# Attention stage: rotary heads two query tiles at a time, and another order of turns, scores and values

### Which function is being tuned?

```python
def window_sink_gqa(q, k, v, sinks):          # A: 8 heads, band of 2 chunks
    ...
    sc = jnp.einsum('bncvgd,bnlvd->bnvgcl', qc, kb).astype(jnp.float32) * (HEAD_DIM ** -0.5)
    ...
    m = jnp.maximum(jnp.max(sc, axis=-1, keepdims=True), sink)
    p = jnp.exp(sc - m)
    p = p / (jnp.sum(p, axis=-1, keepdims=True) + jnp.exp(sink - m))
    o = jnp.einsum('bnvgcl,bnlvd->bncvgd', p.astype(v.dtype), vb)
...
def chunk_relbias_attention(q, k, v, rel_bias):   # B: 8 heads, band of 9 chunks
    ...
    sc = jnp.einsum('bnchd,bnlhd->bnhcl', qc, kb).astype(jnp.float32) * (HEAD_DIM ** -0.5) + bias
    ...
    p = jax.nn.softmax(sc, axis=-1)
    o = jnp.einsum('bnhcl,bnlhd->bnchd', p.astype(v.dtype), vb)
```

### What does the change do?

The rotary heads are taken two tiles at a time: a step covers tiles i and i+1 of a pair of heads, with four lanes of scores, maxima and exponentials, one copy per tile of both heads' turned probabilities, and one copy, one turn group and one division for the two outputs. In every step TensorE now does all turns of s-2, then the output's turn of s-4, then the scores of s, then the values of s-3. A third bank takes the turned fifth blocks of both heads of a B tile, and the turned output in its other half. VectorE copies and divides ahead of the maxima; the exponentials wait for the turns of the step before theirs. The fetches of SyncE and their wait are the same text. Cut to its core; `N_PAIR` is 4, `NT` 16, `A_WIN` 2, `B_WIN` 5:

```diff
-    UNITS_ALL = [(J, i) for J in range(len(JOBS)) for i in range(NT)]
-    NB = len(UNITS_ALL)
+    STEPS = ([(J, (i,)) for J in range(N_PAIR) for i in range(NT)]
+             + [(J, (i, i + 1)) for J in range(N_PAIR, 2 * N_PAIR) for i in range(0, NT, 2)])
+    NS = len(STEPS)
...
+    def units(s):
+        return s if s <= A0 else A0 + 2 * (s - A0)
+
...
+    def columns(s, j, w):
+
+        full = win(s) * P
+        return slice(j * A_FULL + full - w, j * A_FULL + full)
+
...
+    def pieces(s):
+
+        if is_a(s):
+            return [(j, [(j, x, y) for x in range(2) for y in range(tiles(s, j))]) for j in range(2)]
+        near, last = min(tiles(s, 0), 4), [(0, x, 4) for x in range(2) if tiles(s, 0) > 4]
+        return [(j, part) for j, part in ((0, [(0, 0, y) for y in range(near)]),
+                                          (1, [(0, 1, y) for y in range(near)]), (2, last)) if part]
+
...
+    def fillings(s, j):
+
+        return uses[j][min(max(s, 0), NS)]
 
...
-        turned = [room.bank(f"turned{j}") for j in range(2)]
+        turned = [room.bank(f"turned{j}") for j in range(3)]
         sum_o = room.bank("sum_o")
-        o_turned = room.bank("o_turned")
+        o_turned = turned[2][:, 2 * P:4 * P]
...
+        def copy(engine, instruction, s, j, part):
+
+            after(engine, s_o, 2 * units(s - 1) if s >= 1 else 0)
+            engine.wait_ge(s_t[j], fillings(s, j) + 1)
+            if j == 2:
+                after(engine, s_ot, s - 1)
+            heads, n = sorted({x for _, x, _ in part}), len(part) * P
+            unit, _, y = part[0]
+            w = n // len(heads)
+            at = unit * A_FULL + y * P
+            instruction(turned_sb[:, s % 2, heads[0]:heads[-1] + 1, at:at + w],
+                        turned[j][:, 0:n].rearrange("p (h c) -> p h c", h=len(heads))).then_inc(s_copied[j], 1)
...
-                for step in range(NB + 4):
+                for step in range(NS + 4):
                     if step >= 4:
                         copy_o(step - 4)
-                    if 2 <= step < NB + 2:
-                        copy(act, copied, step - 2, 0, 0)
-                    if 1 <= step < NB + 1:
-                        exp(step - 1, 0)
-                    if 2 <= step < NB + 2:
-                        copy(act, copied, step - 2, 1, 0)
-                    if 1 <= step < NB + 1:
-                        exp(step - 1, 1)
-                    J, late = divmod(step, NT)
-                    if late == 7 and 1 <= J < 2 * N_PAIR:
-                        store(J - 1)
-                    if step == NB - HT + 6:
+                    for lane in range(4):
+                        if 1 <= step < NS + 1 and lane < len(lanes(step - 1)):
+                            exp(step - 1, *lanes(step - 1)[lane])
+                        if 2 <= step < NS + 2 and lane == 0:
+                            copy(act, copied, step - 2, *pieces(step - 2)[0])
...
+                    after(dve, s_exp, 2 * units(s - 1) if s >= 1 else 0)
...
-                for step in range(NB + 5):
-                    if step >= 5:
-                        divide(step - 5)
-                    if 2 <= step < NB + 2:
-                        copy(dve, dve.tensor_copy, step - 2, 0, 1)
-                    if step < NB:
-                        maxima(step, 0)
-                        maxima(step, 1)
-                    if 2 <= step < NB + 2:
-                        copy(dve, dve.tensor_copy, step - 2, 1, 1)
+                for step in range(NS + 4):
+                    if 2 <= step < NS + 2:
+                        for j, part in pieces(step - 2)[1:]:
+                            copy(dve, dve.tensor_copy, step - 2, j, part)
+                    if step >= 4:
+                        divide(step - 4)
+                    if step < NS:
+                        for lane in lanes(step):
+                            maxima(step, *lane)
...
+                    after(pe, s_max, 2 * units(s))
+                    for j, i in enumerate(tokens):
+                        w, end = width(s, j), (i + 1) * P
+                        halves = [(0, w, j * BANK)] if w <= BANK else [(0, w // 2, 0), (w // 2, w, BANK)]
+                        for a, b, bank in halves:
+                            for n, (qp, kp) in enumerate(((0, 0), (0, 1), (1, 0))):
+                                for x in range(2):
+                                    rows = slice(x * HD, (x + 1) * HD)
+                                    last = pe.matmul(sum_s[x][:, bank:bank + b - a],
+                                                     first.q[Q % Q_RING][qp][rows, i % BT * P:(i % BT + 1) * P],
+                                                     first.k[kp][rows, end - w + a:end - w + b],
+                                                     start=n == 0, stop=n == 2)
+                                    if n == 2 and b == w:
+                                        last.then_inc(s_s, 1)
+
...
+                def turn(s):
+
+                    if s == 0:
+                        pe.wait_ge(s_ident, 2)
+                    for b, part in pieces(s):
+                        j, x, _ = part[-1]
+                        pe.wait_ge(s_exp, 2 * (units(s) + j) + x + 1)
+                        after(pe, s_copied[b], fillings(s, b))
+                        if b == 2:
+                            after(pe, s_out, s - 2)
+                        for z, (j, x, y) in enumerate(part):
+                            at = columns(s, j, tiles(s, j) * P).start + y * P
+                            last = pe.transpose(turned[b][:, z * P:(z + 1) * P], probs(s, x, slice(at, at + P)),
+                                                ident[:, :])
+                        last.then_inc(s_t[b], 1)
+
+                def values(s):
+
+                    J, tokens = STEPS[s]
+                    for b in range(3):
+                        after(pe, s_copied[b], fillings(s + 1, b))
+                    after(pe, s_o_sb, s)
+                    for j, i in enumerate(tokens):
+                        w = tiles(s, j)
+                        for y in range(w):
+                            tile = i + 1 - w + y
+                            v_at = v_t[(J * N_BLK + tile // BT) % V_RING]
+                            at = j * A_FULL + y * P
                             for x in range(2):
...
+                                last = pe.matmul(sum_o[x * HD:(x + 1) * HD, j * P:(j + 1) * P],
+                                                 v_at[:, 0 if is_a(s) else x, tile % BT, :],
+                                                 turned_sb[:, s % 2, x, at:at + P],
+                                                 start=y == 0, stop=y == w - 1)
+                                if y == w - 1:
+                                    last.then_inc(s_o, 1)
+
+                def turn_out(s):
+                    pe.wait_ge(s_o_sb, s + 1)
+                    after(pe, s_out, s)
+                    after(pe, s_copied[2], fillings(s + 2, 2))
+                    for j in range(len(STEPS[s][1])):
+                        last = pe.transpose(o_turned[:, j * P:(j + 1) * P], o_sb[:, s % 2, j * P:(j + 1) * P],
+                                            ident[:, :])
+                    last.then_inc(s_ot, 1)
+
+                for step in range(NS + 4):
+                    if 2 <= step < NS + 2:
+                        turn(step - 2)
                     if step >= 4:
                         turn_out(step - 4)
-                    if 3 <= step < NB + 3:
+                    if step < NS:
+                        score(step)
+                    if 3 <= step < NS + 3:
                         values(step - 3)
-                    if step == NB:
+                    if step == NS:
                         norm.start_pe(pe)
                 after(pe, s_max, 2 * NB)
-                idle_turns(pe, sum_s[NB % 2], ident, 30)
+                idle_turns(pe, sum_s[0], ident, 30)
 
 
 def over_pairs(engine, pairs, body):
...
```

More of the change, by code:

```diff
@@ L1116, in stage_attention @@
     JOBS = [("b", x) for x in range(N_PAIR)] + [("a", x) for x in range(N_PAIR)]
-    UNITS_ALL = [(J, i) for J in range(len(JOBS)) for i in range(NT)]
-    NB = len(UNITS_ALL)
+    STEPS = ([(J, (i,)) for J in range(N_PAIR) for i in range(NT)]
+             + [(J, (i, i + 1)) for J in range(N_PAIR, 2 * N_PAIR) for i in range(0, NT, 2)])
+    NS = len(STEPS)
+    NB = len(JOBS) * NT
     N_QUARTER = len(JOBS) * N_BLK
@@ L1121, in stage_attention, with is_a, job_end, lanes @@
     A_FULL = A_WIN * P
[L1123 to L1155, removed]
+    def is_a(s):
+        return s >= A0
+    def units(s):
+        return s if s <= A0 else A0 + 2 * (s - A0)
+    def job_end(J):
+        return NT * (J + 1) if J < N_PAIR else A0 + NT // 2 * (J + 1 - N_PAIR)
+    def lanes(s):
+        return [(j, x) for j in range(len(STEPS[s][1])) for x in range(2)]
+    def win(s):
+        return A_WIN if is_a(s) else B_WIN
+    def tiles(s, j):
```

(190 more changed lines are left out.)

### What did one profiled run look like?

How to read it: one execution, slowest core, us unless ns; L and a number is a source line. 1 busy time by engine, 2 the same in 40 slices (tenths; PEclk the granted TensorE clock), 3 DMA queues, 4 the chain that set the end, 5 groups by cost and what they waited for, 6 DMA issues and landing times.

```text
span 2798.5 us, 41169 instructions
## 1 busy us (share of the span) xinstructions
PE 2741.3 (98%) x14774; PEld 2249.8 (80%) x14774; DVE 1555.9 (56%) x2465; ACT 1091.2 (39%) x2229; POOL 1087.0 (39%) x882
## 2 busy tenths in 40 slices
PE   9999999999999999999998999999999999999998
PEld 9888888777766788888886888887888887888876
DVE  3356664567676332333336666668766666654364
ACT  6434333377787223333325333334333332222342
POOL 7644454301011112311216555455655453552252
PEclk9999999999999999999999999999999999999999
DMA  8657868534366334022326333335333236544454
GB/s 280 235 179 254 267 210 272 172 125 140 115 184 216 135 132 173 32 89 80 91 64 225 113 98 102 98 99 199 120 110 98 90 110 213 219 145 148 139 171 136
DMA packets 260112, 425.45 MB, mean 152 GB/s; under 512 B 18256, under 2 KB 157520, under 8 KB 258896
## 3 DMA queue, kind: packets, MB, share of 16 engines
q1 hardware_dynamic: 222512, 355.29, 38.5%
q10 hardware_dynamic: 37408, 67.65, 7.8%
HBM read 282.35 MB, written 135.27 MB: 149 GB/s over the span
## 4 chain that ended last, share of the span: by engine, by line
PE 55%; DVE 2%; DMA 1%; POOL 1%; ACT 1%; issue 0%; SPq 0%; POOLq 0%; ACTq 0%; DVEq 0%
PE gu_acc L51 10%; PE gu_acc L52 10%; PE gu_acc L53 10%; PE down_acc L51 4%; PE down_acc L53 4%; PE down_acc L52 4%; PE cross_sum_o L51 2%; PE cross_sum_s L51 2%; PE cross_sum_s L53 2%; PE cross_sum_o L53 2%; PE cross_sum_o L52 2%; PE cross_sum_s L52 2%; PE cross_turned L2185 0%; PE cross_turned L1903 0%; DMA gu_t<-t_d 0%
## 5 line engine op out<-in xcount | busy, mean ns | idle before, releaser
L51 PE MATMUL gu_acc<-gu_t,shared_m 128*128 128x512 f32 x704 | 276.0, 392 | 5.0 <-DVE gu_t L2507 5.0
L52 PE MATMUL gu_acc<-gu_t,shared_m 128*128 128x512 f32 x704 | 275.0, 391 | 0.0
L53 PE MATMUL gu_acc<-gu_t,shared_m 128*128 128x512 f32 x704 | 274.9, 391 | 0.0
L350 POOL TENSOR_TENSOR front_wq_lo<-front_wq_raw,front_wq_hi 128x1024 fp32r<-128x1024 f32 x72 | 178.9, 2486 | 201.9 <-ACT front_wq_hi L346 201.7
L2450 ACT ACTIVATE shared_m<-kept_x 128x512 fp32r<-128x512 f32 x175 | 109.4, 628 | 210.8 <-PE gu_acc L53 187.8
L51 PEld LDWEIGHTS gu_acc<-gu_t,shared_m 128*128 128x128 f32 x704 | 132.8, 189 | 35.6 <-issue 4.7
L53 PEld LDWEIGHTS gu_acc<-gu_t,shared_m 128*128 128x128 f32 x704 | 132.7, 189 | 27.8
L52 PEld LDWEIGHTS gu_acc<-gu_t,shared_m 128*128 128x128 f32 x704 | 132.9, 189 | 27.3
L346 ACT ACTIVATE front_wq_hi<-front_wq_raw 128x1024 fp32r<-128x1024 f32 x72 | 76.2, 1058 | 187.0 <-PE qkv_acc L53 100.7
L51 PE MATMUL gu_acc<-shared_m 128*128 128x512 f32 x352 | 138.0, 392 | 2.9 <-POOL shared_m L2423 2.5
L53 PE MATMUL gu_acc<-shared_m 128*128 128x512 f32 x352 | 137.6, 391 | 0.0
(11 more groups left out here) (353 smaller groups left out, 7653.1 us busy)
## 6 DMA issues: line engine op xcount, KB each, us to landing
front_wq_raw<-in_w_in ACTq DMA_DIRECT2D x69, 512.0 KB, 4.0
head_h<-qk_d SPq DMA_DIRECT2D x48, 512.0 KB, 4.6
ahead_w_even<-in_w_gate SPq DMA_DIRECT2D x44, 512.0 KB, 4.5
kept_x<-in_w_up SPq DMA_DIRECT2D x44, 512.0 KB, 4.3
a_d<-gu_a_mix SPq DMA_DIRECT2D x88, 256.0 KB, 3.2
a_d<-gu_a SPq DMA_DIRECT2D x66, 256.0 KB, 4.2
kept_x<-in_w_down SPq DMA_DIRECT2D x56, 256.0 KB, 4.7
shared_m<-a_d SPq DMA_DIRECT2D x19, 704.0 KB, 4.2
```

The costliest lines, as they stand in the source:

```text
L51: pe.matmul(out, l_hi, r_hi, start=first, stop=False)
L52: pe.matmul(out, l_hi, r_lo, start=False, stop=False)
L53: return pe.matmul(out, l_lo, r_hi, start=False, stop=last)
L350: pool.tensor_tensor(self.lo[:, i % Q_SLOTS, :], self.raw[:, i % Q_SLOTS, :], raw(self.hi[:, i % Q_SLOTS, :]), ALU.subtract).then_inc(self ...
```

### What were the times without the change?

| | |
|---|---|
| median of three runs | 2800.1 us |
| profiled execution | 2800.31 us |
| its span | 2798.5 us |
| TensorE matmuls busy | 2741.3 us (98%) |
| VectorE, ScalarE, GpSimd busy | 1555.9, 1091.2, 1087.0 us |
| first and last scores of the stage start at | 534.5 and 885.6 us |
| first maxima of the rotary heads start at | 762.1 us |
| windows 650 to 700 us (B): TensorE, VectorE, ScalarE busy | 48.9, 34.6, 36.8 of 50 us |
| window 800 to 820 us (A): the same | 20.0, 15.3, 17.5 of 20 us |

### What was predicted before the run?

TensorE was taken to have no slack in attention, and to wait for late fetches in rotary quarters 18 to 31. Losses of 23 us, less gains of 2 and 11, gave +10 us: 2809 us, range 2797 to 2819.

### What happened to the run time?

New time over old: 1.0068, so slower.

The changed kernel took 2820.0 us (median of four runs, 2815.9 to 2822.1) beside 2800.2 us for the kernel before on the same chip: a ratio of 1.0068, 95% interval 1.0051 to 1.0086. It is slower by 20 us.

A forecast was written before the change was run, and what follows sets the result against it.

The forecast's parts named there:

- The relative-position half gains one pause between matmul shapes per tile, 11 us.: Attention stage, jobs 0 to 3: three shape changes per step instead of four save 0.17 us for each of 64 tiles.
- The rotary step of two tiles would take 3.2 us if it were fed.: Rotary tiles on TensorE: 3.2 us per two-tile step against 3.8 us now, taken alone worth some 19 us more.
- TensorE is ready for a fetched quarter's scores 4.6 us after the release.: Rotary fetches: from releasing values to the fetched quarter's first scores, one step plus turns and pauses, 4.6 us instead of 10.
- From the first issue of a fetch to the first scores 7.2 us.: Rotary fetch: last issue 1.7 us after the first, landing 5.3 us later, so 7.0 us, plus 0.2 in the quarter's sum.
- From those scores to the next release 2.1 us, so that a quarter lasts 9.3 us.: Rotary quarter: next release 2.1 us after its scores begin; 7.0 + 0.2 + 2.1 = 9.3 us instead of 7.57.
- Fourteen quarters lose 1.6 us each, 23 us, and the two before them gain about 2.: Rotary half: quarters 18 to 31 lose 23 us to late fetches; the two before gain about 2 us together.
- The other side: fetches at their best, 6.1 us, bring 2796 us or less.: Rotary fetches landing at 6.1 us: quarter about 8.2 us, total 2796 or 2793; chances within 0.2% 0.20, faster 0.14.

### Why was the prediction wrong?

The prediction was 2809 us, range 2797 to 2819, slower with a chance of 0.66. The kernel came out slower, at 2820 us, 1 us outside the range and at twice the loss forecast (20 us instead of 10 us).

The main cause of the outcome is the lead of the rotary fetches. Queries, keys and values of four tiles are fetched when the values of the quarter three before are done. With steps of two tiles that release comes one step and some turns ahead of the scores that need the data, 3.7 to 5.4 us, where it had been 9.5 to 9.9 us, and a fetch takes 7.3 us. Fourteen times TensorE waited for the last transfer, 41.8 us in all, and behind most of these waits it ran at half its clock. With the fetch released earlier and nothing else altered the kernel took 2759.2 us, 61 us less than the changed kernel and 41 us less than the one before. The same earlier fetch in the kernel before left it at 2799.2 us beside 2800.3.

Step by step:

- *The relative-position half gains one pause between matmul shapes per tile, 11 us.* Borne out in the main: 12.5 us, from 227.0 to 214.5. A full tile takes 3.67 us where it took 3.82, which makes 9.6 us for 64 tiles; the steps with few key tiles gained more, as TensorE's waits for VectorE's copies, 5.9 us before, are gone, which the sum had not counted. TensorE in this half went from one group of weight loads to the next with 0.17 to 0.19 us between shapes, and grouping the turns removed one of four such pauses. The Trainium skill, page TensorEngine Tiling (Array Packing), section "Key Properties", says that changing the tiling mode drains TensorE; the trace of this half agrees: the pauses of 0.17 to 0.19 us stand where the shape changes, and none between the turns and the output's turn, which share a shape.
- *The rotary step of two tiles would take 3.2 us if it were fed.* Nearly: with the early fetch it took 3.11 or 2.90 us, the rotary half 96.2 us instead of 124.2 us. That gain is 28 us, where the forecast set it at some 19, and the late fetch hides it.
- *TensorE is ready for a fetched quarter's scores 4.6 us after the release.* Nearly: 3.7 to 5.4 us, 4.4 on the mean.
- *From the first issue of a fetch to the first scores 7.2 us.* Borne out: 7.3 us on the mean of the thirteen quarters from 19 on, 6.6 to 8.3. The longest was one where the store of a job's output ran beside it.
- *From those scores to the next release 2.1 us, so that a quarter lasts 9.3 us.* This is the step that failed. A quarter lasted 10.2 us (twelve of them in 888.77 - 766.14 = 122.6 us), so 2.9 us lay between scores and release. The 2.1 us had been summed from durations of the kernel before, at a granted clock of 1.00. Where the clock stayed up that was right: scores at 824.97 us, next issue at 826.98, 2.0 us. Where it fell it was 3.6 us: scores at 834.43, next issue at 838.00, with 1.57 us for value loads that take 0.85 at full clock. Of the thirteen quarters that end in another release, eight took 3.5 to 3.6 us from scores to release, four 2.0 and one 2.5. The term that was mis-sized is this one, 2.9 us instead of 2.1, in fourteen quarters 11 us; the fetch, 7.3 us instead of 7.2, adds 1. The rotary half's loss was forecast at 21 us and measured at 32.9.
- The clock as the cause of this term was tested: with twenty extra turns of the identity to keep TensorE at work ahead of each wait, and the fetch as late as before, the granted clock was 0.97 to 1.00 instead of 0.84, and the rotary half 147.6 us instead of 157.1; the kernel took 2812.7 us. Of nine quarters the seven without a store of a job's output beside their fetch lasted 9.3 us there on average, the length forecast. The rest of the way to 96.2 us is the lead itself: 51 us of waits and of the turns that fill them.
- *Fourteen quarters lose 1.6 us each, 23 us, and the two before them gain about 2.* By its own figures a quarter lost 9.3 - 7.57 = 1.73 us, 24 us in all, so the sum was 1 us short. Measured, a quarter lost 10.2 - 7.76 = 2.5 us, 34 us in all (7.76 is 124.2 us over 16 quarters), and the two before them gained 1.8 (16.4 us from the half's first scores to those of the third quarter, where it had been 18.2).
- *The other side: fetches at their best, 6.1 us, bring 2796 us or less.* None of the thirteen was below 6.6 us.

The range was too narrow on its upper side: its terms were all taken at the full clock, in a forecast whose point was that TensorE would begin to wait.

### What carries over to other kernels?

Before work is put into larger steps, list every wait whose value is counted in steps or tiles and work out its lead again in microseconds: a release three steps behind that was harmless at one tile per step used up the slack at two. Where a forecast brings TensorE a new wait, price the work behind the wait at the lower clock as well, not the wait alone. A faster order on the critical engine and a fetch released per buffer, each by its own last reader, belong in one change: here the change without the earlier fetch cost 20 us, and both together gained 41.

### What did the runs show of the hardware that was not expected?

One wait can hold the clock down far longer than the wait itself. The kernel before, with its fetches released three tiles later, took 2880.8 us in its one run. The granted clock fell to 0.50 behind a wait of 3.02 us and was 0.50 over 185 us, though matmuls were busy for 165.73 of the last 167.00 us of it and loads for 108.44. In the changed kernel it was back at the upper level some 7 us after a wait of 3.63 us had ended (0.50 from 840 to 841 us, 0.99 from 841 to 842), with the loads busy for 4.92 of 6.00 us at the lower clock. Which property of the two orders makes the difference was not tested and stays open.

The pause at a change of shape follows the clock: 0.17 us at 1.00 and 0.33 us at 0.50 in most places.

Not all that the lower clock adds to the work is lost when a wait for a transfer follows. In the changed kernel it added some 19 us, and keeping the clock up gave back 9.5 us of the rotary half: the rest had run while TensorE would have waited for the fetch anyway, as waits and filling turns then came to 51 us instead of 41.8.
